# A two-block transformer kernel: an attention gate's projections placed beside the attention heads, and the second block's projections woven with its heads

### Which function is being tuned?

```python
def first_block(...):                     # two layers
    for l in range(DEPTH):
        u = rms_norm(h, norm_mix_pre[l])
        proj = u @ w_in[l]
        ...
        q_r, k_r, v_r, g_r, q_a, k_a, v_a, gate_r, gate_a = parts
        ...
        y_r = retention_branch(q_r, k_r, v_r, g_r, log_decay, pad) @ w_ret_o[l]
        y_a = attention_branch(q_a, k_a, v_a, attn_sink[l], pad) @ w_att_o[l]
        mix = (jax.nn.sigmoid(gate_r) * y_r + jax.nn.sigmoid(gate_a) * y_a) @ w_mix_o[l]
        h = h + rms_norm(mix, norm_mix_post[l])
        u = rms_norm(h, norm_ff_pre[l])
        ff = jnp.square(jax.nn.relu(u @ w_ff1[l])) @ w_ff2[l]
        h = h + rms_norm(ff, norm_ff_post[l])

def token_mixer(x, w_in, g_sb, g_dil, w_out, rel_bias):   # second block, one layer
    proj = jnp.einsum('bsd,de->bse', x, w_in)
    q_sb, k_sb, v_sb, q_dl, k_dl, v_dl = jnp.split(proj, ...)
    o_sb = stick_breaking_attention(to_heads(q_sb), to_heads(k_sb), to_heads(v_sb))
    o_dl = dilated_attention(to_heads(q_dl), to_heads(k_dl), to_heads(v_dl), rel_bias)
    y = jnp.concatenate([head_rms_merge(o_sb, g_sb), head_rms_merge(o_dl, g_dil)], axis=-1)
    return jnp.einsum('bse,ed->bsd', y, w_out)
```

### Which lines change?

The four blocks of weights between the retention's gate and its projections become two: the eight chunks of the attention gate (gate_a) are taken out there and stand alternately with the eight chunks of the retention's output projection, so that each attention pair has four chunks, three between scores and transposes and one between transposes and values. ScalarE copies the new chunks out raw, and one sigmoid over all eight blocks follows the pairs. In scores and values of attention, and in the scores of retention, the matmuls of the two heads now alternate, tile by tile. In the second block six chunks come ahead of the heads, and the six of the next pair stand between the steps of a pair; heads read queries and keys where the chunks were evacuated, instead of from staged copies. In the last pair the first two output chunks are begun (six of eight feature blocks). The weights in memory are reordered to suit, and two of the experts' weight slots lie elsewhere.

```diff
-G_GATE, G_SIG, G_RET, G_ATT = 0, 2, 6, 10
-G_RETO, G_ATTO, G_MIX, G_FF = 12, 14, 15, 17
+G_GATE, G_SIG, G_RET, G_ATT = 0, 2, 4, 8
+G_RETO, G_ATTO, G_MIX, G_FF = 10, 14, 15, 17
...
-                with pe.Fori(0, 4) as i:
+                with pe.Fori(0, 2) as i:
                     group(G + G_SIG + i, A + A_SIG + i * 2, X, TOK)
...
                     bank = [[0, 1, 4], [5, 2, 3]]
-                    for j in range(2):
-                        p = slice(64 * j, 64 * j + 64)
-                        if j == 1:
-
+                    for t, (t0, tn) in enumerate(TILES):
+                        if t == 1:
                             pe.wait_ge(v_ready, u * 2 + 2)
-                        for t, (t0, tn) in enumerate(TILES):
+                        for j in range(2):
+                            p = slice(64 * j, 64 * j + 64)
                             mm = pe.matmul(ps[bank[j][t]][0:tn, 0:TOK], k_rot[p, t0:t0 + tn], q_rot[p, :],
                                            start=True, stop=True)
-                        mm.then_inc(scores, 1)
+                            if t == 2:
+                                mm.then_inc(scores, 1)
                     next_chunk(1)
...
-                def reto_chunk(i, s):
-
-                    pe.wait_ge(y_lo, (l + 1) * 2 * PAIRS)
-                    chunk(G + G_RETO + i, s, s % 2, A + A_RETO + i * 2 + s // 2, FF, range(KT), TOK)
+                def beside(i, q, s):
+
+                    if s == 0:
+                        pe.wait_ge(y_lo, (l + 1) * 2 * PAIRS)
+                    chunk(G + G_RETO + i * 2 + q, s, s % 2, A + A_RETO + i * 4 + (2 * q + s // 2),
+                          X if s % 2 else FF, range(KT), TOK)
 
                 with pe.Fori(0, PAIRS // 2) as i:
                     for q in range(2):
@@ -627,15 +626,16 @@
                         pe.wait_ge(a_rot, l + 1)
                         pe.wait_ge(a_v, l + 1)
                         pe.wait_ge(a_qrot, u + (l + 1))
-                        for j in range(2):
-                            p = slice(64 * j, 64 * j + 64)
-
-                            pe.wait_ge(a_lo, u * 2 + (j + 1))
-                            for t, (t0, tn) in enumerate(TILES):
+                        pe.wait_ge(a_lo, u * 2 + 2)
+                        for t, (t0, tn) in enumerate(TILES):
+                            for j in range(2):
+                                p = slice(64 * j, 64 * j + 64)
                                 mm = pe.matmul(ps[3 * j + t][0:tn, 0:TOK], q_rot[p, t0:t0 + tn], k_rot[p, :],
                                                start=True, stop=True)
-                            mm.then_inc(a_scores, 1)
-                        reto_chunk(i, 2 * q)
+                                if t == 2:
+                                    mm.then_inc(a_scores, 1)
+                        for s in range(3):
+                            beside(i, q, s)
                         for j in range(2):
                             pe.wait_ge(a_prob, u * 2 + j + 1)
                             for k, (k0, kn) in enumerate(TILES):
@@ -643,16 +643,17 @@
                                     mm = pe.transpose(ps[3 * j + k][0:kn, t0:t0 + tn], prob[0:tn, j, t, k0:k0 + kn],
                                                       sq[0:tn, IDENT, 0:tn])
                             mm.then_inc(a_pt, 1)
-                        reto_chunk(i, 2 * q + 1)
+                        beside(i, q, 3)
                         pe.wait_ge(a_ptc, u * 2 + 1)
                         turn_q(i * 2 + (q + 1))
-                        for j in range(2):
-                            p = slice(64 * j, 64 * j + 64)
-                            pe.wait_ge(a_ptc, u * 2 + j + 1)
-                            for k, (k0, kn) in enumerate(TILES):
+                        pe.wait_ge(a_ptc, u * 2 + 2)
+                        for k, (k0, kn) in enumerate(TILES):
+                            for j in range(2):
+                                p = slice(64 * j, 64 * j + 64)
                                 mm = pe.matmul(ps[3 * j][p, 0:TOK], v_tok[0:kn, 0, k, p], prob_t[0:kn, j, k, :],
                                                start=k == 0, stop=k == 2)
-                            mm.then_inc(a_o, 1)
+                                if k == 2:
+                                    mm.then_inc(a_o, 1)
 
...
-            with pe.Fori(0, 6) as i:
-                group(i + G_QKV, i * 2 + A_QKV, X, SEQ, (x1_lo, 0))
-
...
+            def qkv_chunk(n):
+
+                chunk(G_QKV + n // SLOTS, n % SLOTS, n % 2, A_QKV + n // 2, X, range(KT), SEQ,
+                      split_k=(x1_lo, 0) if n == 0 else None)
+
+            def in_gates(n):
+
+                pe.wait_ge(acc_free[n % 2], A_QKV + n // 2 + 2)
+                return gates[:, n, 0:SEQ]
+
+            def out_part(c, ks, last):
+
+                if not last:
+                    pe.wait_ge(split_ready, G_OUT * SLOTS + (c + 1 + SLOTS))
+                    pe.wait_ge(acc_free[c], A_OUT + 1)
+                for i, k in enumerate(ks):
+                    pe.matmul(lin[c][:, 0:SEQ], w_lo[:, c, k, :], f_hi[:, 8 + k, 0:SEQ],
+                              start=not last and i == 0, stop=False)
+                    pe.matmul(lin[c][:, 0:SEQ], w_hi[:, c, k, :], f_lo[:, 8 + k, 0:SEQ], start=False, stop=False)
+                    mm = pe.matmul(lin[c][:, 0:SEQ], w_hi[:, c, k, :], f_hi[:, 8 + k, 0:SEQ],
+                                   start=False, stop=last and i == len(ks) - 1)
+                if last:
+                    mm.then_inc(chunk_done, 1)
+
+            halves = (slice(0, 64), slice(64, 128))
 
             def head_output(u, kind, ready, weights_t):
 
-
-                pe.wait_ge(s_v, u * 2 + (kind + 1))
-                for j in range(2):
-                    p = slice(64 * j, 64 * j + 64)
-                    pe.wait_ge(ready, u * 2 + (j + 1))
-                    pe.matmul(ps[4 - kind][p, 0:SEQ], v_tok[:, kind, 0, p], weights_t[:, j, 0:SEQ],
+                pe.wait_ge(s_v, u + 1)
+                pe.wait_ge(ready, u * 2 + 2)
+                for j, p in enumerate(halves):
+                    pe.matmul(ps[4 + kind][p, 0:SEQ], v_tok[:, kind, 0, p], weights_t[:, j, 0:SEQ],
                               start=True, stop=False)
-                    mm = pe.matmul(ps[4 - kind][p, 128:SEQ], v_tok[:, kind, 1, p], weights_t[:, j, SEQ:384],
+                for j, p in enumerate(halves):
+                    mm = pe.matmul(ps[4 + kind][p, 128:SEQ], v_tok[:, kind, 1, p], weights_t[:, j, SEQ:384],
                                    start=False, stop=True)
                 mm.then_inc(s_o, 1)
 
-            with pe.Fori(0, PAIRS) as u:
-                for kind in range(2):
-                    stage_values(u, kind)
-                for j in range(2):
-                    p = slice(64 * j, 64 * j + 64)
-                    q, k = staged_q[0], staged_k[0]
-                    pe.wait_ge(s_stage, u * 2 + 1)
+            for n in range(6):
+                qkv_chunk(n)
+            for u in range(PAIRS):
+                def more(c):
+                    if u + 1 < PAIRS:
+                        qkv_chunk(6 * u + 6 + c)
+                    elif c in (4, 5):
+                        if c == 4:
+                            pe.wait_ge(s_lo, 6)
+                        out_part(c - 4, (0, 1, 2, 4, 5, 6), False)
+
+                q, k = in_gates(6 * u), in_gates(6 * u + 1)
+                if u > 0:
+                    pe.wait_ge(s_rs, u * 2)
+                for j, p in enumerate(halves):
                     pe.matmul(ps[j][:, 0:SEQ], k[p, 0:128], q[p, 0:SEQ], start=True, stop=True)
+                for j, p in enumerate(halves):
                     pe.matmul(ps[j][:, SEQ:384], k[p, 128:SEQ], q[p, 128:SEQ], start=True, stop=True)\
                         .then_inc(s_z, 1)
+                q, k = in_gates(6 * u + 3), in_gates(6 * u + 4)
+                pe.wait_ge(bias_s, 32)
                 for j in range(2):
-                    p = slice(64 * j, 64 * j + 64)
-                    q, k = staged_q[1], staged_k[1]
-                    pe.wait_ge(s_stage, u * 2 + 2)
-
-                    pe.wait_ge(bias_s, 32)
-                    pe.matmul(lin[j][:, 0:384], sq[:, FLIP, :], at(head_bias, u * 2 + j, 384),
+                    pe.matmul(ps[2 + j][:, 0:384], sq[:, FLIP, :], head_bias[:, u * 2 + j, :],
                               start=True, stop=False)
-                    pe.matmul(lin[j][:, 0:128], q[p, 0:128], k[p, 0:128], start=False, stop=False)
-                    pe.matmul(lin[j][:, 128:384], q[p, 128:SEQ], k[p, 0:SEQ], start=False, stop=True)\
+                for j, p in enumerate(halves):
+                    pe.matmul(ps[2 + j][:, 0:128], q[p, 0:128], k[p, 0:128], start=False, stop=False)
+                for j, p in enumerate(halves):
+                    pe.matmul(ps[2 + j][:, 128:384], q[p, 128:SEQ], k[p, 0:SEQ], start=False, stop=True)\
                         .then_inc(d_S, 1)
```

(157 more changed lines are left out.)

24 lines of the change are left out of this document (13 added, 11 removed).

### What does the profiler show before the change?

One profiled execution on the slowest core, in us unless ns is written; L12 is line 12 of the kernel. 1 busy time (PEld: TensorE's weight loads), 2 busy tenths in 40 slices (PEclk: granted clock), 3 DMA queues, 4 the chain that ended last, 5 costly groups with the idle time before them and its releaser, 6 DMA issues.

```text
span 1918.8 us, 33494 instructions
## 1 busy us (share of the span) xinstructions
PE 1746.9 (91%) x10740; PEld 1487.7 (78%) x10740; DVE 1251.6 (65%) x1965; ACT 1061.6 (55%) x1609; POOL 4.3 (0%) x10
## 2 busy tenths in 40 slices
PE   6999998899979999988999979776899999999995
PEld 5987667799968978657899979456677777777773
DVE  3456556776754456557767654456589888988884
ACT  5644444443436645444434334543588888888883
POOL 0000000000000000000000000000000000000000
PEclk9999888899989999889999989777899999999997
DMA  6532312254533522215354535013599999999992
GB/s 226 175 121 87 99 55 99 99 181 168 177 132 130 171 90 92 77 45 165 122 184 164 183 134 183 3 36 135 189 369 379 372 377 392 384 374 379 395 375 105
DMA packets 100606, 365.69 MB, mean 191 GB/s; under 512 B 11632, under 2 KB 11760, under 8 KB 100288
## 3 DMA queue, kind: packets, MB, share of 16 engines
q1 hardware_dynamic: 99760, 362.13, 52.1%
q0 software_dynamic: 784, 2.80, 0.5%
HBM read 363.82 MB, written 1.06 MB: 190 GB/s over the span
## 4 chain that ended last, share of the span: by engine, by line
PE 75%; DVE 9%; issue 5%; ACT 5%; DVEq 3%; DMA 2%; ACTq 0%; SPq 0%
PE banks L496 16%; PE banks L498 15%; PE banks L500 15%; PE banks L823 11%; DVE w_lo L1747 3%; DVE f_lo L1747 2%; PE banks L898 2%; PE banks L811 2%; PE banks L578 1%; PE banks L585 1%; PE banks L653 1%; PE banks L841 1%; PE banks L521 1%; PE banks L643 1%; PE banks L831 1%
## 5 line engine op out<-in xcount | busy, mean ns | idle before, releaser
L1308 DVE TENSOR_TENSOR w_lo<-raw,w_hi 128x1024 fp32r<-128x1024 f32 x296 | 361.3, 1223 | 235.7 <-ACT w_hi L941 227.7
L496 PE MATMUL banks<-x_hi,w_lo 128*128 128x272 f32 (+1 forms) x1632 | 480.9, 295 | 26.9 <-DVE x_lo L1322 11.5
L500 PE MATMUL banks<-x_hi,w_hi 128*128 128x272 f32 (+1 forms) x1632 | 474.0, 290 | 0.0
L498 PE MATMUL banks<-x_lo,w_hi 128*128 128x272 f32 (+1 forms) x1632 | 473.3, 290 | 0.0
L941 ACT ACTIVATE w_hi<-raw 128x1024 fp32r<-128x1024 f32 x296 | 311.4, 1054 | 134.6 <-PE banks L500 125.4
L496 PEld LDWEIGHTS banks<-x_hi,w_lo 128*128 128x128 f32 x1632 | 311.4, 191 | 41.2 <-issue 33.8
L498 PEld LDWEIGHTS banks<-x_lo,w_hi 128*128 128x128 f32 x1632 | 311.6, 191 | 0.3
L500 PEld LDWEIGHTS banks<-x_hi,w_hi 128*128 128x128 f32 x1632 | 311.9, 191 | 0.0
L496 PE MATMUL banks<-f_hi,w_lo 128*128 128x272 f32 x704 | 213.9, 304 | 7.7 <-DVE head_y L1492 5.0
L498 PE MATMUL banks<-f_lo,w_hi 128*128 128x272 f32 x704 | 210.3, 299 | 0.0
L500 PE MATMUL banks<-f_hi,w_hi 128*128 128x272 f32 x704 | 210.0, 298 | 0.0
(11 more groups left out here) (292 smaller groups left out, 2436.1 us busy)
## 6 DMA issues: line engine op xcount, KB each, us to landing
raw<-in_weights SPq DMA_DIRECT2D x473, 512.0 KB, 3.4
zone<-in_weights SPq DMA_DIRECT2D x96, 512.0 KB, 5.7
h<-in_weights SPq DMA_DIRECT2D x96, 512.0 KB, 6.1
whole<-in_weights SPq DMA_DIRECT2D x15, 512.0 KB, 7.6
h<-in_h_in SPq DMA_DIRECT2D x1, 1088.0 KB, 5.1
rope_t<-in_rope SPq DMA_DIRECT2D x1, 1088.0 KB, 10.3
probs<-bias_dram POOLq DMA_DIRECT2D x1, 1024.0 KB, 8.5
gain_rows<-in_ln_rows POOLq DMA_DIRECT2D x2, 512.0 KB, 4.9
```

Source lines behind the costliest of these rows:

```text
L496: pe.matmul(lin[bank][:, 0:n], w_lo[:, s, lhs_k + i, :], hi[:, k, 0:n], start=first and i == 0, stop=False)
L498: pe.matmul(lin[bank][:, 0:n], w_hi[:, s, lhs_k + i, :], lo[:, k, 0:n], start=False, stop=False)
L500: mm = pe.matmul(lin[bank][:, 0:n], w_hi[:, s, lhs_k + i, :], hi[:, k, 0:n], start=False, stop=last and i == steps - 1)
L1308: TT(w_lo[:, s, :, :], raw[:, s, :, :], w_hi[:, s, :, :], ALU.subtract).then_inc(split_ready, 1)
```

### How fast was the old version?

| | |
|---|---|
| time, median of 3 runs | 1922.85 us (1922.35 to 1925.74) |
| the profiled execution's own time | 1920.91 us |
| its span | 1918.8 us |
| busy: PE, PEld, DVE, ACT | 1746.9, 1487.7, 1251.6, 1061.6 us |
| mean granted TensorE clock | 0.942 of full speed |

### Faster or slower?

Run time went down by 5.0%.

The kernel takes 1827.17 us (median of 4 runs, 1825.90 to 1829.30), against 1922.6 us before: a ratio of 0.9502, 95% interval 0.9486 to 0.9519, 95.4 us less. The forecast was 1852 us, with a range from 1830 to 1882 us.

What follows compares the result with a forecast made beforehand. It took TensorE's instruction order, with waits and a lowered clock inside it, to set the time where the change acts. Savings of 36 + 8 + 31 = 75 us, less 5, gave 1852 us, range 1830 to 1882.

Steps and rivals of the forecast that it cites:

- the second block: Second block's heads: 48 us of moved chunks, less 21 for three longer pairs, plus 4 at the last pair: 31 us saved.
- retention: Retention's scores in the first block, heads alternated: 1 us saved per pair, 8 us in all.
- the two layers' gates and attention pairs: First block: 25 us less per layer at the gates, +4 in attention pairs, 3 for the sigmoid: 18 saved, 36 for two.
- the reserve: 5 us taken off the sum for splits and evacuations ahead of the softmax in ScalarE's and VectorE's order.
- woven pair of 28 us: Second block's pair with chunks: 16 + 9 us and some 3 us of waits, 28; +7 x 3 = 21 us.
- The discount: Retention's alternated scores put at only 1 us a pair, while attention's scores and values were to lose some 3.3 us per pair.
- The overlap of the two halves: First block's attention: alternated heads use different array halves at about twice the rate; scores and values lose some 3.3 us per pair.
- a wait of 1.66 us behind the values: Attention pairs: both halves end together, so the copies behind the values show as a wait, forecast at 1.7 us.
- The sigmoid: First block, each layer: one sigmoid over all eight gate blocks costs 3 us.
- The strongest way to end slower: Added chunks and ScalarE/VectorE wait on each other, some 10 us more in each of 11 woven pairs: 1960 us; slower 0.03.

### Why was the prediction wrong?

It had the direction right, and its sum, 70 us, was 25 us short of the 95.4 us measured: 1827.17 us lies 2.8 us outside its range. Of the 25 us about 9 are missing in the second block, 5 in retention and 5 in the two layers' gates and attention pairs (36 us forecast, 19.4 and 21.4 in the traces), and 5 are the reserve.

**The main cause of the gain.** No matmul was taken away. In the kernel before, TensorE waited, ran at half clock or used half of its array wherever heads were worked on: in the second block's heads it was busy for 59.4 of 87.7 us, at a granted clock of 0.77. The change fills the waits with independent chunks, lets the two heads' half-array matmuls overlap, and takes copies out of the way between pairs. Taken away from the changed kernel one by one, the attention heads' alternation is worth 21.5 us, that of retention's heads 13.3 us and the second block's weaving 20.5 us; direct reads of queries, keys and values, with the scores first, are worth 24.1 us put alone into the kernel before. These are not shares of one sum (three are taken from the end and one is added to the start), but they name the large pieces. In layer 0 of the first block the gate stage is 24.4 us shorter without the attention gate's eight chunks, and the attention pairs that take them in are only 1.1 us longer, with 3.9 us more for the sigmoid behind them. With the attention heads in their old order these pairs are 11.6 us longer than before (97.25 against 85.61): the chunks' filling of waits and the alternation each carry about half.

**Second block: the step that failed.** The prediction put its gain at 31 us, from 48 us for eighteen moved chunks, 21 us for three longer pairs and 4 us at the last pair. The trace has 52.0, 17.6 and 5.5 us, 39.9 in all. Its woven pair of 28 us was right (28.2 measured). Two readings of the trace before were off. It took the first pair, 21.3 us, for all; the three are 22.4 us on average (1199.06 to 1266.14). And it took 2.7 us for a chunk from 45 matmuls in a window of 5 us, but such a count includes matmuls that only reach into the window; 42 start in it, 2.86 us a chunk, and all 24 take 69.7 us (1127.20 to 1196.9), 2.9 us each. Nor did it name the staged copies: it explained the whole gain by the weaving, and with the weaving alone undone the changed kernel lost only 20.5 us (1847.69 us), while direct reads, with the scores first, made the kernel before 24.1 us faster (1899.53 us). There TensorE had waited 4.00 us at the start of each pair for VectorE's copy of the values, which stood behind the norm of the pair before, and the heads ran at a granted clock of 0.77; without the pause the clock was 1.00. So the step that failed is the price of the second block: a first pair and an inflated count stood for all of them, and the copies and the pause that they made were put at nothing.

**Retention.** It allowed 1 us a pair, 8 us, although it expected the same alternation to halve attention's scores. With the old order put back alone the kernel took 1840.48 us, 13.3 us more: 1.66 us in each of 8 pairs, all that the matmuls had gained, since TensorE hardly ever waits there (0.15 us a pair). The discount had no row behind it.

**Attention pairs.** It expected 22 us a pair, +4 us a layer on a base of 21.0, which is again the first pair for all; measured were 86.7 us for the four pairs of layer 0, +1.1 on 85.6, and 85.4 us in layer 1 both before and after. The overlap of the two halves was right: scores 1.75 and values 1.74 us instead of 3.4 to 3.7 and 3.4. So was the price, a wait of 1.66 us behind the values where 1.7 was forecast. The Trainium skill, in TensorEngine Tiling (Array Packing), section Key Properties, says of the array's tiles: "Different tiles can execute LdWeights and Matmul in parallel"; the trace agrees, 1.75 us for twelve records that took 3.41 in turn. What it did not forecast is that the old order also costs clock: with it put back alone the kernel took 1848.64 us, 21.5 us more, of which 1.6 us a pair, 13 in all, is rate and wait. The other 9 us go with a lower granted clock: 0.81 in the first and 0.93 in the last pair of layer 0, which took 27.0 and 25.4 us, where TensorE was busy all the time or nearly so. The changed kernel's own four pairs of layer 0 stand at 0.96, and at 0.84 in the kernel before.

**The parts need each other.** Alternation of the attention heads alone, in the kernel before, gave 3.7 us (1919.29 us) and not 21.5: what it saved in the scores came back in longer waits of the transposes for the softmax, 2.6 us in a pair, where only one chunk stands between. Three chunks (9.2 us, 234.62 to 243.81) cover that chain. The prediction put the filled waits and the overlap into one sum and did not say that the second depends on the first.

**The sigmoid.** 3 us were forecast a layer for one sigmoid over all eight gate blocks behind the pairs; the output chunks around it take 3.9 us more in layer 0 and 3.3 in layer 1. ScalarE's timeline of the kernel after:

```profile
274.81 1.28 ACT L1126 ACT_TABLE_LOAD   x1 [0.87 <-DVE f_lo L1541]
276.11 2.02 ACT L1126 ACTIVATE gates<-gates 128x2176 f32<-128x2176 f32 x1
278.15 1.28 ACT L80 ACT_TABLE_LOAD   x1
```

Two table loads of 1.28 us surround 2.02 us of work, and TensorE's second output chunk waits 4.15 us. The Trainium skill, in ScalarE: Activation LUTs, section What ACT_TABLE_LOAD costs, has about 1283 ns for a load; the trace agrees with 1.28 us.

**The reserve.** 5 us were taken off for splits and evacuations that stand ahead of the softmax in ScalarE's and VectorE's order. No such wait appeared: the transposes do not wait in attention, and inside the second block's woven pairs the waits are 0.35 to 0.64 us. The strongest way to end slower, 10 us more in each of the 11 woven pairs, did not come, by the same waits.

### What carries over to other kernels?

Where TensorE stands in a chain of short steps, first ask which wait stands before each step and whether a copy, not the arithmetic, is what it waits for: here removing copies and the pause they made was worth as much as weaving in eighteen chunks (24.1 us in the kernel before, 20.5 us in the changed one). Matmuls that use different halves of the array are worth alternating in the program, as here, but the gain only reaches the time where the next dependent step is covered by other work (21.5 us with three chunks there, 3.7 with one). And price a repeated stage by the mean of all its repetitions, and an instruction by the distance of starts, not by one instance or by a window's count.

### What did the runs show of the hardware that was not expected?

- The granted clock fell to half while TensorE was never idle. With attention's heads in turn, 6.9 us of 64-row or 64-column matmuls back to back (255.07 to 262.00; values 3.39 us, scores 3.68 us) were followed by a window at 0.50 with TensorE busy for 2.00 of 2.00 us. In both layers values and scores stand so at six places; behind three of them the clock fell (to 0.50 in the last pair of layer 0, to 0.58 and 0.55 in windows of 2 us in layer 1), and behind three it stayed at 1.00. What decides it stays open.
- The overlap of half-array matmuls depends on their order in the program: twelve records took 3.41 us with each head's six together and 1.75 us alternated, the same in two different steps of the kernel (64-row scores, and values with 64 output columns at 3.39 and 1.74 us). Short runs overlapped in either order: eight records of the second block's first scores took 0.86 us with the heads in turn (1199.06 to 1199.92, before) and alternated (1093.01 to 1093.87, after).
- A bare pair of the second block was shorter with the old matmul order than with the new one: 15.4 us with direct reads alone, 16.65 us with the change's order and the chunks first. In the second, TensorE waits 1.44 us before the next pair for ScalarE to read the variance from a bank that the next scores write, and its granted clock is 0.90 where it is 1.00 in the first. The wait comes with the changed kernel's banks, and its chunks hide it; that it explains the difference was read from the two traces and not tried by itself.
